# Turning slabs and making the heads' y in the two column halves of TensorE

### What does this kernel compute?

```python
proj = x @ w_in
z, xbc, dt_raw, pool_in, gate_raw = jnp.split(proj, IN_SPLITS, axis=-1)
xbc, new_conv = causal_dwconv(xbc, s_conv, conv_w, conv_b)
y, new_ssm = ssd_scan(xs, dt, a, bm, cm, s_ssm)        # per head: (C B^T * decay) @ (x * dt)
y = y + d_skip.astype(jnp.float32)[:, None] * xs.astype(jnp.float32)
y_a = gated_rmsnorm(y.reshape(bsz, l, D_INNER), z, norm_w).astype(x.dtype) @ w_br
y_b, new_pool = pool_mix(pool_in, s_pool, start_pos, w_pool, pool_scale)
mix = (g_a * y_a + g_b * y_b) @ w_out
x1 = layer_norm(ALPHA * x + mix, ln1_g, ln1_b)
h, new_ffn = causal_dwconv(x1 @ w_up, s_ffn, fconv_w, fconv_b)
hg, hv = jnp.split(h, 2, axis=-1)
x2 = layer_norm(ALPHA * x1 + (jax.nn.silu(hg) * hv) @ w_down, ln2_g, ln2_b)
```

### Which lines change?

Two matmuls are cut into two each. In `turn_slab` 64 channels of the slab stand at a time, and go to partitions 0 to 63 or 64 to 127 of `turned`. In `y_heads` the 64 channels of one head stand, and only that head's 34 columns of decays move; before, the 128 channels of two heads stood, the columns of both heads (68) and of what lies behind them moved, 128 in all, and only a head's own part of the result was used. The y of both heads of a tile now lies in the same columns, so `y_out` is one copy in place of two, and the padding behind `decay` goes.

```diff
-        dec_flat = sb("decay", [2, HG * Q + P - 2 * Q])
-        dec = dec_flat[:, :, 0:HG * Q].rearrange("p c (h i) -> p c h i", i=Q)
+        dec = sb("decay", [2, HG, Q])
...
                 for t in range(cols // P):
-                    ins = pe.matmul(turn[:, t * P:t * P + tokens], slab_sb[0:rows, TURNS[n] % 2, t * P:(t + 1) * P],
-                                    fold[0:rows, 0:tokens], start=True, stop=True)
+                    for half in range(2):
+                        at = t * P + HALF * half
+                        ins = pe.matmul(turn[HALF * half:HALF * (half + 1), t * P:t * P + tokens],
+                                        slab_sb[0:rows, TURNS[n] % 2, at:at + HALF], fold[0:rows, 0:tokens],
+                                        start=True, stop=True)
                 ins.then_inc(slab_turned, 1)
...
                 for t in range(GT):
                     for c in range(2):
-                        ins = pe.matmul(s_a[:, P * t:P * (t + 1)], xdt[:, c, P * t:P * (t + 1)],
-                                        dec_flat[:, c, 2 * Q * t:2 * Q * t + P], start=c == 0, stop=c == 1)
+                        for half in range(2):
+                            at = P * t + HALF * half
+                            ins = pe.matmul(s_a[HALF * half:HALF * (half + 1), P * t:P * t + Q],
+                                            xdt[:, c, at:at + HALF], dec[:, c, 2 * t + half], start=c == 0, stop=c == 1)
                 ins.then_inc(y_mm, 1)
...
-                for h in range(2):
-                    rows = slice(HEAD_DIM * h, HEAD_DIM * (h + 1))
-                    heads_y = s_a[rows, :].rearrange("p (t c) -> p t c", c=P)[:, :, Q * h:Q * (h + 1)]
-                    act.activation(yt[rows, :, 0:Q], heads_y, ACT.Copy).then_inc(y_read, 1)
+                heads_y = s_a[:, :].rearrange("p (t c) -> p t c", c=P)[:, :, 0:Q]
+                act.activation(yt[:, :, 0:Q], heads_y, ACT.Copy).then_inc(y_read, 1)
```

More of the change, by code:

```diff
@@ L990, in gate_y @@
                 dve.wait_ge(ty_ready, g + 1)
-                dve.wait_ge(y_read, 2 * g + 2)
+                dve.wait_ge(y_read, g + 1)
                 dve.tensor_reduce(yt[:, :, Q], ty, AX_X, ALU.add).then_inc(red_done, 1)
@@ L1155, in _ @@
             dve.memset(cc_flat[:, 2 * GT * R:], 0.0)
-            dve.memset(dec_flat[:, :, HG * Q:], 0.0)
             dve.memset(u6[:, :, 0:CONV_K - 1], 0.0)
```

### Where does the old version spend its time?

How to read it: one execution, slowest core, us unless ns; L and a number is a source line. 1 busy time by engine, 2 the same in 40 slices (tenths; PEclk the granted TensorE clock), 3 DMA queues, 4 the chain that set the end, 5 groups by cost and what they waited for, 6 DMA issues and landing times.

```text
span 1051.8 us, 12817 instructions; the slowest of 8 cores (1046.9 to 1051.8 us)
## 1 busy us (share of the span) xinstructions
PE 898.0 (85%) x4970; PEld 447.3 (43%) x4970; DVE 301.4 (29%) x595; ACT 251.5 (24%) x393; POOL 305.7 (29%) x516
## 2 busy tenths in 40 slices
PE   5799999999999999999999867777777777776674
PEld 4476666666667656676644212111111111111111
DVE  5533455534455443544623112000000000000012
ACT  3325254243425335344421011000000000000000
POOL 1245554534444343543420002222222222200000
PEclk9899999999999999999999998999999999999898
DMA  9999999899999999989999999999999999999997
GB/s 278 342 328 327 329 286 303 271 310 315 321 320 282 314 310 323 331 277 317 296 336 320 345 327 337 326 336 331 335 334 330 332 334 325 342 321 328 335 322 295
DMA packets 92156, 335.81 MB, mean 319 GB/s; under 512 B 10240, under 2 KB 11328, under 8 KB 91712
## 3 DMA queue, kind: packets, MB, share of 16 engines
q1 hardware_dynamic: 92096, 335.00, 97.3%
HBM read 329.90 MB, written 5.06 MB: 318 GB/s over the span
## 4 chain that ended last, share of the span: by engine, by line
PE 54%; DMA 40%; SPq 2%; issue 1%; POOL 1%; DVE 1%; ACT 0%; POOLq 0%
DMA w_raw<-in_weights 40%; PE acc L597 24%; PE grp L608 7%; PE grp L609 7%; PE grp L610 7%; PE turned L620 3%; SPq L508 2%; PE ssd_a L683 1%; PE ssd_b L696 1%; POOL w_low L1190 1%; PE ssd_a L649 0%; PE ssd_c L690 0%; PE ssd_b L673 0%; PE ssd_c L673 0%; PE ssd_c L664 0%
## 5 line engine op out<-in xcount | busy, mean ns | idle before, releaser
L597 PE MATMUL acc<-w_raw,x 128*36 128x512 f32 (+1 forms) x704 | 182.1, 610 | 68.7 <-DMA w_raw<-in_weights 63.5
L608 PE MATMUL grp<-x_pack,w_high 128*128 128x258 f32 x640 | 185.6, 290 | 0.6 <-POOL w_low L1190 0.6
L609 PE MATMUL grp<-x_pack,w_high 128*128 128x258 f32 x640 | 181.7, 284 | 0.0
L610 PE MATMUL grp<-x_pack,w_low 128*128 128x258 f32 x640 | 179.6, 281 | 0.0
L597 PE MATMUL acc<-w_raw,x_back 128*50 128x512 f32 x704 | 168.2, 608 | 8.2 <-issue 8.2
L1190 POOL TENSOR_TENSOR w_low<-w_raw,w_high 128x384 fp32r<-128x384 f32 x81 | 108.8, 1349 | 224.5 <-ACT w_high L740 224.4
L608 PEld LDWEIGHTS grp<-x_pack,w_high 128*128 128x128 f32 x640 | 120.3, 188 | 28.9 <-issue 28.0
L597 PE MATMUL acc<-w_raw,hidden 128*36 128x512 f32 x344 | 93.8, 623 | 38.8 <-DMA w_raw<-in_weights 38.6
L610 PEld LDWEIGHTS grp<-x_pack,w_low 128*128 128x128 f32 x640 | 122.0, 191 | 0.0
L609 PEld LDWEIGHTS grp<-x_pack,w_high 128*128 128x128 f32 x640 | 121.1, 189 | 0.0
L597 PEld LDWEIGHTS acc<-w_raw,x 128*36 128x36 f32 x704 | 29.6, 114 | 203.3 <-DMA w_raw<-in_weights 185.6
(11 more groups left out here) (211 smaller groups left out, 754.6 us busy)
## 6 DMA issues: line engine op xcount, KB each, us to landing
w_raw<-in_weights SPq DMA_DIRECT2D x617, 512.0 KB, 14.4
x_raw<-in_x SPq DMA_DIRECT2D x4, 516.0 KB, 9.1
state_s<-in_state SPq DMA_DIRECT2D x1, 2048.0 KB, 21.9
out_ssm_p<-state_p SPq DMA_DIRECT2D x1, 2048.0 KB, 20.1
out_ssm_s<-state_s SPq DMA_DIRECT2D x1, 2048.0 KB, 19.5
w_raw<-in_weights SPq DMA_DIRECT2D x4, 256.0 KB, 19.1
constants<-in_constants SPq DMA_DIRECT2D x1, 396.0 KB, 15.2
params<-in_params SPq DMA_DIRECT2D x1, 385.0 KB, 13.8
```

The lines of the kernel that those rows point to most:

```text
L597: ins = pe.matmul(acc[n % 2][at:at + slab_tokens(n), 0:cols], standing(kind, i, k), raw[:, s % RING, j * cols:(j + 1) * cols], start=k < 2 ...
L608: pe.matmul(out, whi[:, SPLITS[s] % HIGHS, c], x_pack[:, k, 0, :], start=first, stop=False)
L609: pe.matmul(out, whi[:, SPLITS[s] % HIGHS, c], x_pack[:, k, 1, :], start=False, stop=False)
L610: ins = pe.matmul(out, wlo[:, s % RING, c], x_pack[:, k, 0, :], start=False, stop=last)
```

### How fast was the old version?

| | before |
|---|---|
| time, median of 3 runs (lowest to highest) | 1055.11 us (1052.76 to 1131.14) |
| the profiled execution: its time | 1053.89 us |
| the profiled execution: span of the slowest core (all cores) | 1051.8 us (1046.9 to 1051.8) |
| TensorE matmul, busy (share of the span), records | 898.0 us (85%), 4970 |
| TensorE weight load, busy | 447.3 us (43%) |
| VectorE, ScalarE, GpSimd, busy | 301.4, 251.5, 305.7 us |
| read and written | 335.81 MB, mean 319 GB/s |
| chain of waits that ended last | TensorE 54%, DMA of weights 40% |

### What was expected?

TensorE was taken to bound the kernel up to about 560 us, the weights' DMA later; 18 us saved on TensorE, about 14 reaching the end, gave 1054 - 14 = 1040 us, range 1028 to 1053.

### Faster or slower?

Faster: a run takes 1.2% less time than it did.

| | before | after |
|---|---|---|
| time, median of 4 runs each (lowest to highest) | 1053.93 us (1052.42 to 1131.14) | 1049.45 us (1040.84 to 1057.9) |
| ratio after / before, 95% interval | | 0.9884 (0.9866 to 0.9902) |
| span of core 4 in the profiled execution | 1051.8 us | 1034.4 us |
| TensorE on core 4: matmul busy, records | 898.0 us, 4970 | 861.8 us, 5574 |

The kernel is 1.2% faster, about 12 us. In two of the four runs after (the profiled one, 1057.2 us, is one) and in most runs of the experiments (all those of the heads' y alone, whose ratio of 1.0123 therefore says nothing of the edit) two or more cores had a lower clock, so the ratio rests on the other two, 1040.84 and 1041.69 us, the rows after are of core 4 at full clock, and the experiments are compared by runs with all cores at full clock and by the mean span of cores 4 to 7 where these four were.

The account below looks back on a forecast made before the run.

Parts of the forecast that it names:

- That TensorE bounds only up to 560 us, and that nothing is won behind it: Whole kernel: TensorE time saved before about 560 us counts, some 35 us to be had; behind it DMA sets the pace.
- That the turn and y are set by weight loads, not by what streams: In slab turns, eight loads of 128 columns fill 0.97 us for 50 streamed columns; turns and y take 43 us together.
- That the loads of the slab slots show what a load costs: Slab slots: four loads of 50 columns into the two halves fill 0.17 us, so cost goes by a load's columns.
- That nothing is won if the loads only follow each other, and that the start and end of each group leave a little over: Turns and y: side-by-side loads save 21 us, loads following each other nothing; a little is left over at group ends.
- The size on TensorE, 18 us: Turns and y before 560 us: about half their time, 21 us, less group starts and ends, leaves 18 us saved.
- The part lost to the DMA, 4 us: Before 560 us: DMA already moves 0.95 of its share, so of 18 us saved about 14 reach the end.
- The other side, 1097 us: Turns and y: each half record keeps a full one's 0.13 us, adding 43 us; 0.05 was given for slower.

Follow-up runs that it names:

- the heads' y alone: The kernel before with only the heads' y in halves, turns as before; cores 4 to 7 came to 1042.5 us over six runs, 6.6 us less than before.

### Why was the prediction right, and what its sum got wrong?

The measured ratio of 0.9884 is 12 us less than 1053; forecast were 14 us less and 1040, and measured were 1040.8 and 1041.7.

**The main cause.** The kernel became faster because TensorE, which bounds the first 540 us, loads weights into the two column halves of its array side by side. Two loads of 64 columns, one into each half, take 59 ns, where one of 128 took 112, so a y went from 1.81 to 1.01 us ahead of a whole-array matmul (between slabs from 1.98 to 0.90), and a turn between slabs from 1.02 to 0.45. With the same records ordered one half first, so that most loads follow each other, the time was 1047.3 us against 1041 for the change and 1053 before: about half of the gain is gone with the order alone. Between the first and the last y, where the gain arises, it is 9.3 of 14.3 us (418.0 us against 408.7 and 423.0). The Trainium skill, TensorEngine Tiling (Array Packing), section Key Properties, says that different tiles of the array can load weights and multiply in parallel; the starts 7 ns apart agree.

**That TensorE bounds only up to 560 us, and that nothing is won behind it.** Right, and shown: with halves only in the turns behind 570 us, a turn there fell from 1.08 to 0.62 us busy, 13 us in all, and the time ratio was 1.0001 (0.9985 to 1.0017).

**That the turn and y are set by weight loads, not by what streams.** Right. A record of the turn, with 36 or 50 streamed columns, came every 109 to 112 ns before (mean and median), and one of y, with 128, every 112 to 117; the cut of y's stream to 34 columns is thus no cause by itself. One half first, 58 ns per load of 64 columns is about half of 112 for 128. Whether y would have gained with 128 columns still streaming was not run. A slab record of 512 columns holds its half for 429 ns, which by an estimate makes 107 ns for 128, more than the 59 of a pair of loads: the shorter stream may well be a condition of y's gain.

**That the loads of the slab slots show what a load costs.** The forecast read their 0.17 us for four loads of 50 columns as a cost by columns. Their starts in the trace before say more: they lie at 0, 7, 44 and 50 ns, so two loads into the two halves took 44 ns together. That they go side by side, which the forecast put as an if, could be read there.

**That nothing is won if the loads only follow each other, and that the start and end of each group leave a little over.** This step failed. With one half first the kernel was still about 5 us faster than before (mean span of cores 4 to 7 1043.8 us against 1049.1). The ends of the groups beside slabs are a gain: slab, turn and y now all use the array in halves, and the next group's first loads are made while the last group still streams. In the whole change the way from slab to turn or y fell from 523 to 423 ns, and the way back from 206 to 51, together some 0.25 us for a group between slabs. Over the 15 ways in and 17 ways out between the first and the last y that makes 15 x 0.100 + 17 x 0.155 = 4.1 us. Beside matmuls on the whole array the ends cost more than before: the way from them into a turn rose from 119 to 206 ns, the way back from 96 to 152, about 2.0 us in all. So a turn between two such matmuls gained 0.12 us, and one between slabs 0.67. The same page of the Trainium skill, in the same section, says that a change of tiling mode drains TensorE; the 100 ns at a slab's end agree. That it is the change of mode and not the shorter groups is read from the rows, no run took it alone; but shorter groups do not explain why the ends beside whole-array matmuls became longer. With one half first the turns between whole-array matmuls even took 0.15 us more than before, so what that order still gains it gains beside slabs.

**The size on TensorE, 18 us.** Measured between the first and the last y: 8.1 in the turns, 7.6 in y, 2.0 in the slabs, 17.7 together; 1.3 us of longer ends in the whole-array groups go off again. That the sum came so near is luck: it counted 26 turns, of which 20 lie in this stretch, and left out what the ends of the groups give and take.

**The part lost to the DMA, 4 us.** About 6 us were lost, and less than half of that to the DMA. The stretch became 14.3 us shorter, 3.4 less than turns, y and slabs saved: 1.3 are those longer ends, and about 2.1 come with two new waits for VectorE's `y_rows` (1.5 us idle) and one for `w_low` (0.2), which the prediction didn't see. Another 2.6 us were given back behind the last y, where TensorE waits for weights sooner than before.

**The other side, 1097 us,** asked that a half record take as long as a full one. It took a quarter: 28 ns on average against 109 to 117.

### What carries over to other kernels?

Where small f32 matmuls with little to stream are held by their weight loads, cut the standing operand into two halves of 64 columns and issue the halves in turn, lower, upper, lower, upper: the loads then go side by side, and the order is as much the change as the cut. Put them beside work that already uses the halves: a turn between slabs, which do, gained 0.67 us, one between matmuls on the whole array 0.12. Look first which engine bounds the stage: the same edit was worth 8 us where TensorE was busy throughout and nothing where the weights' DMA was at its full share.

### What did the runs show of the hardware beyond that?

The halves run apart far enough that a later matmul may start before an earlier one. With one half first, the slab matmul behind a turn goes to the lower half, and it starts before the last three records of the turn in the upper half (TensorE's timeline, start us, us):

```profile
302.93 0.72 PE L621 MATMUL turned<-fold,slab_copy 114*64 114x50 f32 x13
303.44 0.63 PE L596 MATMUL acc<-w_raw,x_back 128*50 128x512 f32 x1
303.49 0.34 PE L621 MATMUL turned<-fold,slab_copy 114*64 114x50 f32 x3
```

In the program all 16 turn records stand ahead of it. The halves also overlap inside a turn of this run: between whole-array matmuls, where no slab can come in, its first and last starts lie 0.72 us apart, while 15 x 58 ns, loads in one row throughout, would be 0.87 us.
